# Hybrid decoder layer on eight cores: the last chunk's values product turned over, its stages reordered, the attention's transfers placed elsewhere in the queue

## The edit

The values of the last chunk are computed transposed: the weights are stationary and the 262 columns of the chunk move (four tiles of 24 matmuls, in place of three groups of 24 matmuls with 512 columns moving). ScalarE copies the result out of PSUM, and twelve TensorE transposes against the identity turn it back. The keys come ahead of the gates on TensorE, and the rotation of the keys ahead of the gated input on VectorE. The scores of unit 0 stand ahead of the last tile of the gelu branch, whose activation stands after unit 0's probabilities. Transfers of the attention (cached values, masks, the first output weights, the residual x, the stores of k) move to other places of the same queue. GpSimd begins its masks after the sixth of the weight splits.

```diff
             e.wait_ge(raw_out, 2 * c)
-            values(c, 0, 6, slice(OWN.start, OWN.start + P))
-            values(c, 1, 7, slice(OWN.start + P, OWN.stop))
-            e.wait_ge(xa_out, 1)
-            values(c, 2, 3, SMP)
             e.wait_ge(sig_i, JT * c)
-            e.wait_ge(v_out, 2 * c + 2)
+            for j in range(JT):
+                for k in range(KD):
+                    q = slice(P * j, P * j + P)
+                    last = product(ps[:, 4 + j, 0:W], wv_hi[:, k, q], wv_lo[:, k, q], h_hi[c % 2][:, k], h_lo[c % 2][:, k], k == 0, k == KD - 1)
+                last.then_inc(vt_done, 1)
+            in_tiles(c, JT)
+            e.wait_ge(vt_out, 2)
+            e.wait_ge(late_loaded, 48)
+            for m, at_ in enumerate((slice(OWN.start, OWN.start + P), slice(OWN.start + P, OWN.stop), SMP)):
+                for j in range(JT):
+                    last = e.transpose(ps[0:at_.stop - at_.start, 4 + m, P * j:P * j + P], vT[:, j, at_], ident[:])
+                last.then_inc(v_done, 1)
             e.wait_ge(xcl_done, NC)
+            e.wait_ge(raw_out, 2 * LAST + 2)
             gates(c, 0, r_done)
             e.wait_ge(v_out, 2 * c + 3)
             gates(c, 1, i_done)
-            in_tiles(c, JT)
             for n in range(JT):
-                e.wait_ge(sig_i, JT * c + n + 1)
+                e.wait_ge(sig_r, JT * c + n + 1)
                 stream_tile(n, ps[:, n, 0:W], h_hi[c % 2], h_lo[c % 2], True, True)
             for j in range(JT):
-                e.wait_ge(raw_out, 2 * LAST + 1 + j // 2)
+                e.wait_ge(sig_i, JT * c + j + 1)
+                if j == JT - 1:
+                    scores(0)
                 stream_tile(JT + j, ps[:, 4 + j, 0:W], h_hi[c % 2], h_lo[c % 2], True, True)
-            scores(0)
...
-            gated_input(LAST)
+            keys(LAST, 0)
             split_s(0)
             split_s(1)
+            keys(LAST, 1)
+            split_s(2)
+            gated_input(LAST)
+            split_s(3)
+            queries(0)
+            split_s(4)
+            split_s(5)
             rest_of_one(LAST)
             input_scale(LAST)
-            keys(LAST, 0)
-            split_s(2)
-            keys(LAST, 1)
-            split_s(3)
-            split_s(4)
-            split_s(5)
-            queries(0)
             split_s(6)
+            queries(1)
             split_s(7)
-            queries(1)
...
             load_values(2)
-            for n in range(AT_OUT, AT_OUT + RAW):
-                load_s(n)
-            e.wait_ge(gx_done, NC)
-            e.wait_ge(i_done, NC)
-            e.dma_start(msk_halo[:], a["mask_halo"]).then_inc(msk_loaded[0], 16)
-            e.dma_start(msk_smp[:], a["mask_smp"]).then_inc(msk_loaded[1], 16)
+            load_s(AT_OUT)
             for u in range(3, UNITS):
                 load_values(u)
+                if u in (3, 4):
+                    load_s(AT_OUT + u - 2)
+                if u == 5:
+                    e.dma_start(msk_halo[:], a["mask_halo"]).then_inc(msk_loaded[0], 16)
                 if u == 6:
-                    e.dma_start(o["k"], kd[:, :, NEAR:]).then_inc(stored, 16)
-                    e.dma_start(o["k_smp"], ks_new[:]).then_inc(stored, 16)
+                    e.dma_start(msk_smp[:], a["mask_smp"]).then_inc(msk_loaded[1], 16)
+                if u == 7:
+                    load_s(AT_OUT + 3)
             e.wait_ge(ya_done, 3)
-            e.dma_start(x1[:], a["x_own"]).then_inc(x1_loaded, 16)
+            for i in range(4):
+                if i == 2:
+                    e.wait_ge(valued, UNITS - 1)
+                    load_s(AT_OUT + RAW)
+                e.dma_start(x1[:, 2 * i:2 * i + 2], a["x_own"][:, 2 * i:2 * i + 2]).then_inc(x1_loaded, 16)
+            e.wait_ge(valued, UNITS)
+            for n in range(AT_OUT + RAW + 1, AT_GU):
+                load_s(n)
             e.dma_start(o["lru_h"], h_out[:]).then_inc(stored, 16)
-            for n in range(AT_OUT + RAW, STREAM):
+            e.dma_start(o["k"], kd[:, :, NEAR:]).then_inc(stored, 16)
+            e.dma_start(o["k_smp"], ks_new[:]).then_inc(stored, 16)
+            for n in range(AT_GU, STREAM):
                 load_s(n)
```

More of the change, by code:

```diff
@@ L136, in build @@
         rot = place("rot", at_rot, [P, JT, C])
+        vT = place("vT", at_rot, [P, JT, W])
         vst = [place(f"vst{i}", at_vst + i * D_ATT * 4, [P, D_ATT]) for i in range(2)]
@@ L175, in build @@
         kf2 = place("kf2", at_kf2, [P, N2 * STEP2 // P, JT, P])
-        at_kd = at_kf2 + N2 * STEP2 * JT * 4
+        vs_b = place("vs_b", at_kf2 + N2 * STEP2 * JT * 4, [P, CACHED // P - 4, D_ATT])
+        at_kd = 2 * WT
         kd = place("kd", at_kd, [P, JT, DENSE])
@@ L180, in build @@
         at_vs = at_ks + JT * SMP_KEYS * 4
-        vs = place("vs", at_vs, [P, CACHED // P, D_ATT])
-        at_pm = at_vs + CACHED // P * D_ATT * 4
+        vs_a = place("vs_a", at_vs, [P, 4, D_ATT])
+        at_pm = at_vs + 4 * D_ATT * 4
+        assert at_kf2 + N2 * STEP2 * JT * 4 + (CACHED // P - 4) * D_ATT * 4 <= at_kd
         qb = place("qb", at_h, [P, JT, UNITS, 2 * QT])
@@ L265, in build @@
         conv_saved = sem("conv_saved")
+        vt_done, vt_out = sem("vt_done"), sem("vt_out")
         block = ctx.enter_context(nc.Block())
@@ L315, in blocks @@
             else:
-                return [(P * i, P, i, vs[:, i]) for i in range(CACHED // P)] + [(CACHED, SS, CACHED // P, vnew)]
+                return [(P * i, P, i, vs_a[:, i] if i < 4 else vs_b[:, i - 4]) for i in range(CACHED // P)] + [(CACHED, SS, CACHED // P, vnew)]
             return [(P * i, P, i if i < 4 else 8, x) for i, x in enumerate(v)]
@@ L415, in _ @@
             e.dma_start(o["conv_a"], c_out[:]).then_inc(stored, 16)
[L416 to L419, removed]
+            e.wait_ge(vt_done, JT)
             for n in range(RAW):
                 load_s(n)
[L422 to L425, removed]
+            for i in range(2):
+                part = slice(2 * i, 2 * i + 2)
+                e.dma_start(vs_a[:, part], a["cache_v"][:, part]).then_inc(smp_loaded, 16)
+            e.wait_ge(k_done, 2 * NC)
+            e.wait_ge(k_stored, 16 * LAST)
             for n in range(RAW, N_OWN - 2):
                 load_s(n)
-            e.wait_ge(k_done, 2 * NC)
-            e.wait_ge(k_stored, 16 * LAST)
             e.dma_start(kd[:, :, 0:NEAR], a["k_all"][LAST - 1, :, :, C - NEAR:]).then_inc(keys_loaded, 16)
@@ L435, in _ @@
                 e.dma_start(kf2[:, i], a["k_all"][c, :, :, lo:lo + P]).then_inc(keys_loaded, 16)
+            e.dma_start(vs_b[:], a["cache_v"][:, 4:]).then_inc(smp_loaded, 16)
+            e.wait_ge(v_out, 2 * LAST + 3)
+            e.dma_start(o["v"][0:P], vd[1][:]).then_inc(out_stored, 16)
+            e.dma_start(o["v"][P:C], vd[2][:]).then_inc(out_stored, 16)
+            e.dma_start(o["v"][C:C + SS], vnew[0:SS]).then_inc(out_stored, 16)
             load_s(N_OWN - 2)
@@ L527, in gates_r @@
                 for j in range(JT):
-                    src = ps[:, 4 + j, 0:XW] if c == LAST else ps[:, 2 + j // 2, C * (j % 2):C * (j % 2) + C]
+                    src = ps[:, j, 0:XW] if c == LAST else ps[:, 2 + j // 2, C * (j % 2):C * (j % 2) + C]
                     e.activation(r_[:, j, 0:xcols(c)], src, ACT.Sigmoid, bias=lru_v[:, 0, j:j + 1]).then_inc(sig_r, 1)
@@ L536, in gates_i @@
                 for j in range(JT):
-                    src = ps[:, j, 0:XW] if c == LAST else ps[:, 4 + j // 2, C * (j % 2):C * (j % 2) + C]
+                    src = ps[:, 4 + j, 0:XW] if c == LAST else ps[:, 4 + j // 2, C * (j % 2):C * (j % 2) + C]
                     e.activation(gi[:, j, 0:xcols(c)], src, ACT.Sigmoid, bias=lru_v[:, 1, j:j + 1]).then_inc(sig_i, 1)
@@ L591, in take_pair @@
                     e.wait_ge(roped, m)
-                b = (m % 2) * 2 + (0 if m // 2 == NC else 4)
+                b = (m % 2) * 2 + (0 if m // 2 >= LAST else 4)
                 e.activation(raw[:, :, 0:n], ps[:, b:b + 2, 0:n], ACT.Identity, scale=scale).then_inc(raw_out, 1)
@@ L599, in take_v @@
                         e.wait_ge(v_stored[0], 16 * LAST)
-                    src, dst = ((ps[:, 6], vd[1][:]), (ps[:, 7], vd[2][:]), (ps[0:SS, 3], vnew[0:SS]))[m]
+                    src, dst = ((ps[:, 4], vd[1][:]), (ps[:, 5], vd[2][:]), (ps[0:SS, 6], vnew[0:SS]))[m]
                 else:
@@ L675, in _, with take_vt, gate_branch @@
             tap0(LAST)
-            take_v(LAST, 0)
-            take_v(LAST, 1)
-            split_xc(LAST)
-            take_v(LAST, 2)
+            def take_vt(half):
+                e.wait_ge(vt_done, 2 * half + 2)
+                e.wait_ge(k_stored, 16 * LAST)
+                pair = slice(2 * half, 2 * half + 2)
+                e.activation(vT[:, pair], ps[:, 4 + 2 * half:6 + 2 * half, 0:W], ACT.Copy).then_inc(vt_out, 1)
+            take_vt(0)
+            split_xc(LAST)
+            take_vt(1)
+            take_pair(2 * LAST, W, (k_done, 2 * LAST + 1), 1.0)
+            split_s(0)
```

(54 more changed lines are left out.)

## What the kernel has to compute

```python
h = rmsnorm(x, p['g_mix'])
z = h @ p['w_in']
xa, ga, q, k, v = jnp.split(z, [...])
xa_c = causal_dwconv(xa_ext, p['conv_a_w'], p['conv_a_b'])
hs = rg_lru(xa_c, ...)                    # sigmoid gates r and i, then a scan
ya = hs * jax.nn.gelu(ga)
yb = attend(partial_rope(q), partial_rope(k), v)   # windows 128, 512, 2048 at steps 1, 4, 16
x = x + jnp.concatenate([ya, yb], -1) @ p['w_out']
h = rmsnorm(x, p['g_ffn'])
uc = causal_dwconv(h @ p['w_ffn_gate'] with history, ...)
x = x + (jax.nn.gelu(uc) * (h @ p['w_ffn_up'])) @ p['w_ffn_down']
y = rmsnorm(x, p['g_final'])
```

## Baseline

| | |
|---|---|
| Median time | 653.28 us |
| The profiled execution's own time | 653.19 us |
| Its span (core 7, the slowest of 8) | 651.4 us |
| Spans of the other seven cores | 641.3 to 650.6 us |
| Mean granted TensorE clock, core 2 (641.3 us) and core 7 (651.4 us) | 0.996 and 0.984 |
| TensorE busy | 619.5 us, 95% |
| VectorE, ScalarE, GpSimd busy | 464.2, 368.3, 118.1 us |
| Chain that ended last | TensorE 90%, DMA 4%, issue 2% |
| Longest wait of TensorE in the span | 10.6 us, at the start |
| DMA share in slices of 2.75 us, 349.5 to 360.5 us | 0.8, 0.9, 0.9, 0.9 |
| The same, 377 to 391 us | 0.8, 0.7, 0.9, 0.9, 0.7 |

### Profiler output for the unedited kernel

One profiled execution on the slowest core, in us unless ns is written; L12 is line 12 of the kernel. 1 busy time (PEld: TensorE's weight loads), 2 busy tenths in 40 slices (PEclk: granted clock), 3 DMA queues, 4 the chain that ended last, 5 costly groups with the idle time before them and its releaser, 6 DMA issues.

```text
span 651.4 us, 13576 instructions; the slowest of 8 cores (641.3 to 651.4 us)
## 1 busy us (share of the span) xinstructions
PE 619.5 (95%) x5593; PEld 584.7 (90%) x5593; DVE 464.2 (71%) x730; ACT 368.3 (57%) x626; POOL 118.1 (18%) x179
## 2 busy tenths in 40 slices
PE   3999999999999999999998879999999999999994
PEld 2989999898999989896996657999999999999994
DVE  4886996969597787966587663777777777764432
ACT  5678565556756547373855473665555555554430
POOL 0071010101010010100111100233433344301121
PEclk9999999999999999999999898899999999999997
DMA  8913202121210202039785581456666565656501
GB/s 238 308 32 131 80 1 85 61 83 64 82 65 29 85 37 82 1 111 284 243 278 160 151 231 36 146 164 203 183 178 181 177 187 176 184 192 190 177 32 66
DMA packets 32982, 87.87 MB, mean 135 GB/s; under 512 B 6292, under 2 KB 10772, under 8 KB 31896
## 3 DMA queue, kind: packets, MB, share of 16 engines
q1 hardware_dynamic: 32488, 86.47, 42.6%
q10 hardware_dynamic: 432, 0.54, 0.4%
HBM read 77.45 MB, written 9.54 MB: 134 GB/s over the span
## 4 chain that ended last, share of the span: by engine, by line
PE 90%; DMA 4%; issue 2%; ACT 1%; DVE 1%; SPq 0%; POOLq 0%; POOL 0%; DVEq 0%
PE ps L1383 28%; PE ps L1385 27%; PE ps L1384 27%; DMA w_raw<-in_w 2%; PE ps L1585 2%; PE ps L1478 2%; PE ps L1559 2%; DMA xh<-in_x_past 1%; PE ps L1501 1%; DVE wv_lo L870 1%; PE ps L1593 1%; PE ps L1394 0%; PE ps L1604 0%; ACT sq_first L627 0%; ACT xc L578 0%
## 5 line engine op out<-in xcount | busy, mean ns | idle before, releaser
L1383 PE MATMUL ps<-h_hi,w_hi 128*128 128x256 f32 (+1 forms) x512 | 146.5, 286 | 11.3 <-DVE w_lo L1026 11.3
L1383 PE MATMUL ps<-h_hi,s_hi 128*128 128x262 f32 x512 | 147.3, 288 | 0.0
L1385 PE MATMUL ps<-h_hi,s_lo 128*128 128x262 f32 x512 | 146.2, 286 | 0.0
L1384 PE MATMUL ps<-h_lo,s_hi 128*128 128x262 f32 x512 | 146.0, 285 | 0.0
L1385 PE MATMUL ps<-h_hi,w_lo 128*128 128x256 f32 (+1 forms) x512 | 145.9, 285 | 0.0
L1384 PE MATMUL ps<-h_lo,w_hi 128*128 128x256 f32 (+1 forms) x512 | 145.5, 284 | 0.0
L874 DVE TENSOR_TENSOR s_lo<-w_raw,s_hi 128x1024 fp32r<-128x1024 f32 x88 | 108.0, 1231 | 27.6 <-ACT s_hi L521 27.6
L521 ACT ACTIVATE s_hi<-w_raw 128x1024 fp32r<-128x1024 f32 x88 | 92.2, 1052 | 37.9 <-PE ps L1385 37.9
L1383 PEld LDWEIGHTS ps<-h_hi,w_hi 128*128 128x128 f32 x512 | 98.5, 192 | 11.6 <-DVE w_lo L1026 11.6
L1384 PEld LDWEIGHTS ps<-h_lo,w_hi 128*128 128x128 f32 x512 | 98.9, 193 | 0.0
L1385 PEld LDWEIGHTS ps<-h_hi,w_lo 128*128 128x128 f32 x512 | 98.2, 192 | 0.0
(11 more groups left out here) (225 smaller groups left out, 1143.2 us busy)
## 6 DMA issues: line engine op xcount, KB each, us to landing
w_raw<-in_w SPq DMA_DIRECT2D x99, 512.0 KB, 4.6
xh<-in_x_past SPq DMA_DIRECT2D x6, 1024.0 KB, 4.9
keys_of_window<-rot SPq DMA_DIRECT2D x7, 512.0 KB, 2.7
values_of_window<-vst SPq DMA_DIRECT2D x14, 256.0 KB, 3.1
kf<-keys_of_window SPq DMA_DIRECT2D x5, 512.0 KB, 8.0
rope<-in_rope_past SPq DMA_DIRECT2D x7, 256.0 KB, 3.5
ks<-in_cache_k SPq DMA_DIRECT2D x4, 448.0 KB, 6.9
va<-values_of_window SPq DMA_DIRECT2D x8, 192.0 KB, 5.0
```

Source lines behind the costliest of these rows:

```text
L1383: e.matmul(out, st_hi, mv_hi, start=first, stop=False)
L1384: e.matmul(out, st_hi, mv_lo, start=False, stop=False)
L1385: return e.matmul(out, st_lo, mv_hi, start=False, stop=last)
```

## Forecast, written ahead of the run

TensorE was taken to bound the kernel where the change acts, busy without a gap from 292 to 346 us. From 653.3 us, 3 us for the front part and 7 us for the attention gave 643 us, range 636 to 650 us.

## On the chip

New time over old: 0.9906, so faster.

The changed kernel takes 647.75 us (median of 11 executions, 644.55 to 650.08). Its ratio to the kernel before is 0.9906, with a 95% interval of 0.9884 to 0.9928, so about 6.1 us less by the ratio. In the profiled execution the slowest core is now core 6, with a span of 647.5 us; the others have 635.4 to 646.7 us. The mean of the eight spans fell from 647.3 to 641.7 us.

The account below looks back on a forecast made before the run.

Parts of the forecast that it names:

- two terms: Front part up to the attention's first scores, about 3 us less; attention, 7 us less.
- the attention term: In the attention's 64 us, spreading masks, output weights and x was to save 7 us of TensorE idling and slowed clock.
- two stalls of TensorE without a named releaser: In the attention, TensorE stands of 3.41 and 3.53 us during DMA bursts; most of the 6.9 us was to go.
- the clock's loss: In the attention TensorE's mean clock was 0.91, below full; perhaps half of the shortfall was to be recovered.
- losing case: Attention stalls stay, and TensorE waits some 6 us for late query and keys behind cached values: 656 us; slower 0.06.

## Afterwards

### Why the prediction was near, and where it was wrong

The forecast was 643 us; 647.75 us was measured, about 6.1 us below before. The direction and the range held, one of its two terms did not. That the time fell inside the range of 636 to 650 us says little for that term: with it at the 1.0 us that was measured the forecast would have been 649 us, inside as well.

**Main cause: the values product.** With only the old product put back, the kernel took 0.9972 (0.9945 to 0.9999) of the time before, against 0.9906 (0.9884 to 0.9928) for the whole change, so the turned product is worth 4.3 us of the 6.1. Of these, 3.9 us are TensorE's own work; up to 0.8 us can be a wait for ScalarE that only the kernel with the old product has. Where 72 matmuls with 512 moving columns took 16.8 us, 96 with 262 columns take 11.7 and twelve transposes 1.2: with three groups of the chunk's columns, one of them of four sample columns only, the old form moved 512 columns for each, whatever the group held. The forecast had 2.9 us for this; it priced the old matmul at 0.225 us from a window whose count takes in matmuls that reach over its edges, where starts are 0.233 apart, and a transpose at 0.123, where twelve take 1.2 us.

**The failed step: the attention term.** The forecast expected 7 us from spreading the transfers of the masks, the output weights and x: most of the 6.9 us of two stalls of TensorE without a named releaser, and half of the clock's loss. The cause that it named, TensorE's instructions arriving late behind data, was right. That spreading the data would take the cause away was wrong. With the transfers put back where they were, the kernel took 0.9922 (0.9895 to 0.9948) of the time before, only 1.0 us more than with them spread, which cannot be told from nothing; as TensorE's wait for keys was by chance 1.0 us shorter in the profiled execution there, spreading may be worth some 2 us, but not 7. Unnamed standing was 6.5 us per core before and is 4.8 after, and the mean granted clock from 340 to 430 us went from 0.945 to 0.964, with the transfers put back 0.960. The stalls are TensorE's instructions arriving behind data: each of the 30 in the changed kernel ends 1.0 to 1.7 us after a 16 KB packet of instructions; with the output weights, masks and x out of the attention's middle 0.4 us of standing were left per core, with hardly any data none. Spreading moves the same bytes to other moments of the same 60 us, and the stalls go with them: the one of 3.06 us lies where the DMA engines are full, with two pieces of x and a tile of weights issued in those 4 us. The forecast's own losing case had said so (the stalls stay, because the bytes are the same). The Trainium skill, "Runtime: NRT & Kernel Launch", section "Instruction fetch mechanics", says that an engine's instructions are refilled in blocks of 16 KiB over a DMA queue of its own and that crossing a block is mostly hidden. This trace agrees on the form, instruction packets of 16 KB on queue 8; hidden the crossing was in the kernel with hardly any data, with the DMA engines 0.10 busy from 350 to 385 us; in the changed kernel, with them 0.59 busy, it was not.

**The waiting ahead of unit 0.** The forecast allowed 2 us ahead of the attention's first scores, for the last query being late. The query was on time (0.2 us after TensorE came for it); what was late were the far keys, the keys of earlier chunks, behind 768 KB of cached values and the stores of the values in the same queue, with the DMA engines 0.9 busy from 308 to 346 us. The forecast had named these keys only in its losing case, so that 2 us came near the 1.9 us of the average core was luck. On the slowest core the wait is 3.8 us, and there the granted clock fell to half during the stand and stayed there for the scores and half the next tile (2.39 us for scores that otherwise take 1.36). With the keys ahead of those transfers in the queue the wait and the half clock behind it are gone and the kernel took 0.9863 (0.9828 to 0.9898) of the time before, 644.3 us; by the middle values the backlog costs 2.8 us, with intervals that overlap by a little. The Trainium skill, "TensorE: Matmul & The Clock Gate", section "Part 1: The HAM clock gate", says that the throttled clock is the default and that activity releases it; the trace agrees, with a granted clock of 0.50 and starts 0.22 us apart after the stand, and 1.00 and 0.12 before it.

**The first scores under the last gelu tile.** Moving them ahead of that tile was forecast at 2 us. With the scores put back behind the tile the kernel took 0.9940 (0.9907 to 0.9973), 2.2 us more by the middle values, with intervals that overlap. Besides cutting the wait for the mask (2.1 us down to 0.4) the tile's new place covers 1.5 us in which the last tile would wait for VectorE's split of its weights, which the forecast had not seen.

The three undoings together make 4.3 + 2.2 + 1.0 = 7.5 us, against 6.1 for the whole change; each has an uncertainty of one to two microseconds, and the waits shift into each other. The other parts of the change were not undone alone (the keys ahead of the gates on TensorE, the new order on VectorE, GpSimd's later masks, the cached values behind the weights in the queue), so what each of them gave or cost is not shown.

### What to carry to other kernels

Where the rows do not fill whole groups of 128, count what moves either way: with 262 rows moving and the square weights standing the product cost 13 us, transposes included, and 16.8 us with 512 columns moving for every partial group of rows. When an engine stands with no named releaser in a stretch of many short instructions, look for one instruction packet among full DMA queues; see whether each stall ends just after such a packet; then take bytes out of that stretch, for moving them about inside it gave 1.0 us here, not told from nothing. When work ahead of a wait gets shorter, look at what the queue still carries before the data of that wait, and let what is needed soonest go ahead.

### What the runs showed that was not expected

Late instructions are a cost of their own, 4.8 us of standing per core in this kernel: with the DMA engines 0.59 busy TensorE was idle for 5.3 of 35 us in the attention, and with them 0.10 busy for 0.4 us, which a mask accounts for; the attention's instructions were the same. And a stand of 3.8 us costs more than itself: the scores after it took 2.39 us, while on the core that waited 1.1 us for the same keys they took 1.41.
